# Token tiles in pairs: the setup of a one-layer hybrid block, with roots per pair, transposes as products with a diagonal, and scale and shift in place

## The chip, the cores and the metric

One core of one Trainium2 chip runs the whole program in one launch. The metric is the device time in microseconds (us) of that core, the median of several executions. The engines are named as the profile names them: PE (TensorE, with PEld for its weight loads), DVE (VectorE), ACT (ScalarE), POOL (GpSimd) and SP (the engine that only issues DMAs here).

## The reference, cut to what matters

All data is float32. SEQ is 512 latent tokens, CTX_LEN 256 context tokens, D_MODEL 1024. What the change touches is the first stage: the modulation vectors, the normalised and modulated tokens, and the input projection that reads them.

```python
def rmsnorm(x, g):
    y = x * lax.rsqrt(jnp.mean(x * x, axis=-1, keepdims=True) + EPS)
    return y * g

def modulate(x, shift, scale):
    return x * (1 + scale) + shift

mod_l = (silu(c) @ w_ada + b_ada)[:, None, :]          # c: (1, 1024), w_ada: (1024, 6144)
mod_c = silu(c_ctx) @ w_ada + b_ada
sh1_l, sc1_l, gt1_l, sh2_l, sc2_l, gt2_l = jnp.split(mod_l, 6, axis=-1)
sh1_c, sc1_c, *_ = jnp.split(mod_c, 6, axis=-1)
h_l = modulate(rmsnorm(x, g_pre_mix), sh1_l, sc1_l)    # 512 latent tokens
h_c = modulate(rmsnorm(ctx, g_pre_mix), sh1_c, sc1_c)  # 256 context tokens
mix_l, _ = token_mixer(h_l, h_c, w_in, ...)            # starts with h_l @ w_in and h_c @ w_in
x_lat = x + gt1_l * rmsnorm(mix_l, g_post_mix)
h2_l = modulate(rmsnorm(x_lat, g_pre_ffn), sh2_l, sc2_l)
out = x_lat + gt2_l * rmsnorm(peer(h2_l, ...), g_post_ffn)   # peer gathers 128 expert rows a token
```

## The kernel before, in words

The 512 latent and 256 context tokens are six tiles of 128 tokens (`NT` = 6; tiles 0 to 3 are latent, 4 and 5 context), each 128 partitions by 1024 in `xin`. The program is written engine by engine, one block each, and every engine runs its block in the order of the code. Semaphores join them. PSUM is used as a ring: the list `plan` names every PSUM tile in the order in which PE fills them, tile n lies in bank n mod 8, and `claim`, `filled`, `release`, `await_bank` and `await_read` take, fill, free and await them.

SP's block issues the loads of weights, one megabyte each, through a ring of four buffers (`wring`). The first eight are the columns of `w_ada` for the first shift and scale (called a0 to a7 below), then the columns of `w_in` follow (w0, w1, ...). A load waits until PE has used the buffer's contents of four loads before. The six token tiles of half a megabyte each (x0 to x5; x4 and x5 are context) are issued between them, one ahead of each of the loads a2 to a7.

The setup runs like this. PE multiplies the two conditioning vectors with a0 to a7 (`ada`, groups 0 to 3 of two loads each, L668). ACT waits for all six token tiles, sums their squares (L981), takes all six roots in one instruction (L984) and copies the four rows of PE's results to `mrow1` (L987). DVE inverts the roots (L1263) and scales the six tiles in place (L1265). PE transposes the 16 pieces of `mrow1` (L683) and then the 48 blocks of 128x128 of the scaled tokens (L692). DVE makes the shift and scale columns `mod1` (L1269 to L1273). Scale and shift are applied on the way out of PSUM, block by block, by ACT for the blocks 0 to 3 of each tile (L994) and by DVE for the blocks 4 to 7 (L1281). The result is `hTl` (latent, for each of the eight blocks k of the model dimension 2x256 tokens) and `hTc` (context, 256 tokens). Only when the last block has been read does PE begin the projection, `project_T` (L703): for each column tile `xl` a product over eight k of 512 columns, and for most of them `xc` of 256 columns.

POOL meanwhile does the rest of the modulation (`ada2`) by itself: its block waits until group 2 of the first half has been filled, loads a piece of `w_ada` by its own queue (L552), multiplies and folds it in four instructions (L565, L568, L570, L572), and so on for 16 pieces. PE sums each pair of them with ones (`ada_sum`, L711) after each pair of column tiles.

After the projection come the convolutions on DVE, the state-space scan, the output projection and, from about 590 us on, the expert stage, in which POOL issues 512 indirect DMAs (L645) of expert rows and DVE, ACT and PE work on the rows as they land.

## Time and profile before

| | |
|---|---|
| runs shown | 2028.49, 2029.11 and 2019.73 us; median 2028.49 us |
| the profiled execution | 2019.99 us, of which the span of the instructions is 2018.2 us |
| busy share of the span | PE 73%, DVE 74%, ACT 25%, POOL 44% |
| DMA | 647.28 MB, mean 321 GB/s; 555.78 MB of them by POOL's queue |

The rows of a timeline give the start of a run of like instructions, its length, the engine, the line, the operation with its tiles and shapes, the number, and in brackets how long the engine was idle before it and what released it. A float32 product on PE shows as two MATMUL records. The granted clock (PEclk) is the share of TensorE's full clock that the chip granted: 1.00 is 2.4 GHz and 0.50 is 1.2 GHz.

### The profile page before, as it was taken

Reading aid. Unit: us, or ns where it says so; the run is one execution under the profiler, and the core shown is the slowest. Engines: PE = TensorE matmul, PEld = TensorE weight load, DVE = VectorE, ACT = ScalarE, POOL = GpSimd, SP = SyncE. Lnnn points to the kernel's source line nnn. Section 1 sums busy time; section 2 is a strip of 40 time slices with the busy share of each in tenths; the row PEclk is TensorE's granted clock in tenths of the full one; section 3 lists DMA queues with packets and bytes.
Section 4 is the critical chain, followed back from the end, with each engine's and each line's share of the span. In section 5 each row is a group of like instructions: output and inputs, shape, how many; then the busy total and the mean of one; then the engine's idle time right before and its main releaser. Section 6 shows DMA issues by size and latency. Waiting matters only on the chain.

```text
span 2018.2 us, 15934 instructions
## 1 busy us (share of the span) xinstructions
PE 1480.0 (73%) x4648; PEld 877.0 (43%) x4648; DVE 1494.8 (74%) x2906; ACT 496.2 (25%) x1412; POOL 889.7 (44%) x658
## 2 busy tenths in 40 slices
PE   7799998988858787777787766767655554555554
PEld 3456786767745555444455433434311111111111
DVE  2555349766067878878887798779888898888876
ACT  2200120112122324322331333233322222222222
POOL 2567502221014534435343455445655554555553
PEclk9899799989968989999988878878878778777777
DMA  9224221113429999999999999999999999999997
GB/s 359 105 104 167 84 84 63 63 63 121 151 119 394 417 422 420 418 400 413 402 402 420 415 343 414 421 412 402 418 408 421 414 416 393 407 422 416 405 421 291
DMA packets 90604, 647.28 MB, mean 321 GB/s; under 512 B 10413, under 2 KB 10773, under 8 KB 12565
## 3 DMA queue, kind: packets, MB, share of 16 engines
q0 software_dynamic: 76448, 555.78, 67.6%
q1 hardware_dynamic: 13376, 90.25, 11.4%
q8 instruction: 38, 0.62, 0.1%
q14 instruction: 49, 0.40, 0.0%
q10 hardware_dynamic: 693, 0.23, 0.0%
HBM read 644.12 MB, written 2.10 MB: 320 GB/s over the span
## 4 chain that ended last, share of the span: by engine, by line
PE 34%; DMA 32%; DVE 19%; issue 8%; ACT 5%; POOL 2%; SPq 0%; DVEq 0%; POOLq 0%; ACTq 0%
DMA arena<-in_peer_uv,arena 31%; PE bank L703 11%; PE bank L949 9%; DVE arena L1674 6%; PE bank L888 4%; DVE arena L1689 3%; PE bank L919 2%; POOL arena L645 2%; PE bank L739 2%; ACT arena L1165 1%; ACT smalls L1170 1%; PE bank L729 1%; DVE arena L1265 1%; PE bank L832 1%; PE bank L818 1%
## 5 line engine op out<-in xcount | busy, mean ns | idle before, releaser
L645 POOL DMA_INDIRECT arena<-in_peer_uv,arena x512 | 700.0, 1367 | 812.7 <-DVE arena L1689 476.3
L949 PE MATMUL bank<-arena,smalls 128*128 128x512 f32 x1024 | 661.0, 780 | 455.3 <-ACT smalls L1170 455.1
L1674 DVE CUSTOM_DVE_ANT_0 arena<-arena 128x1024 f32<-128x1024 f32 x512 | 619.6, 1221 | 179.2 <-DMA arena<-in_peer_uv,arena 177.8
L949 PEld LDWEIGHTS bank<-arena,smalls 128*128 128x128 f32 x1024 | 217.8, 231 | 821.1 <-ACT smalls L1170 629.5
L1689 DVE SCALAR_TENSOR_TENSOR arena<-arena 128x1024 f32<-128x1024 f32 x252 | 322.0, 1278 | 31.8 <-ACT arena L1165 28.4
L703 PE MATMUL bank<-arena 128*128 128x256 f32 (+1 forms) x1216 | 337.8, 435 | 3.8 <-ACT arena L994 3.2
L1160 ACT ACTIVATE arena<-arena 128x2 f32<-128x2 f32 x256 | 52.1, 203 | 944.5 <-DVE arena L1674 944.4
L703 PEld LDWEIGHTS bank<-arena 128*128 128x128 f32 x1216 | 236.5, 196 | 106.1 <-issue 77.4
L1165 ACT ACTIVATE arena<-arena 128x1 f32<-128x1 f32 x512 | 122.9, 287 | 8.7
L919 PE MATMUL bank<-arena 128*128 128x256 f32 x512 | 122.4, 395 | 0.7 <-issue 0.7
L888 PE MATMUL bank<-arena 128*128 128x256 f32 x512 | 116.0, 385 | 1.6 <-DVE arena L1525 1.6
L919 PEld LDWEIGHTS bank<-arena 128*128 128x128 f32 x512 | 102.8, 202 | 28.8 <-issue 15.2
L888 PEld LDWEIGHTS bank<-arena 128*128 128x128 f32 x512 | 99.8, 195 | 25.5 <-issue 12.5
L1170 ACT ACTIVATE smalls<-ident,arena 128x128 f32<-128x128 f32 x256 | 102.8, 402 | 8.4
L565 POOL TENSOR_TENSOR arena<-arena,cs 128x2048 f32<-128x2048 f32 x16 | 57.7, 3607 | 54.3 <-PE bank L711 45.5
L1312 DVE TENSOR_SCALAR arena<-bank,early 128x512 f32<-128x512 f32 (+1 forms) x28 | 18.4, 692 | 83.4 <-PE bank L703 83.4
L1294 DVE SCALAR_TENSOR_TENSOR arena<-bank,early,arena 128x496 f32<-128x496 f32 (+1 forms) x112 | 62.5, 620 | 0.6
L739 PE MATMUL bank<-arena 128*128 128x256 f32 x256 | 60.9, 398 | 0.0
L739 PEld LDWEIGHTS bank<-arena 128*128 128x128 f32 x256 | 51.7, 203 | 10.9 <-issue 3.6
L588 POOL TENSOR_TENSOR arena<-arena 128x256 f32<-128x256 f32 x7 | 5.4, 776 | 97.1 <-DVE arena L1426 97.1
L1000 ACT ACTIVATE arena<-arena 128x512 f32<-128x512 f32 x16 | 10.1, 630 | 149.2 <-DVE arena L1294 149.2
L1532 DVE TENSOR_TENSOR arena<-bank,arena 128x512 f32<-128x512 f32 x8 | 5.5, 687 | 54.6 <-ACT arena L1090 54.6
(241 smaller groups left out, 1333.5 us busy)
## 6 DMA issues: line engine op xcount, KB each, us to landing
arena<-in_w_in SPq DMA_DIRECT2D x40, 1024.0 KB, 6.6
arena<-in_w_ada POOLq DMA_DIRECT2D x16, 1024.0 KB, 5.1
arena<-in_w_out SPq DMA_DIRECT2D x16, 1024.0 KB, 7.2
arena<-in_peer_w_q SPq DMA_DIRECT2D x16, 1024.0 KB, 9.1
arena<-in_w_ada SPq DMA_DIRECT2D x8, 1024.0 KB, 9.9
arena<-in_peer_uv,arena POOLq DMA_INDIRECT x512, 9.1
arena<-in_x SPq DMA_DIRECT2D x4, 512.0 KB, 11.4
out<-arena SPq DMA_DIRECT2D x4, 512.0 KB, 8.4
```

Of the source, the lines that this page charges most:

```text
L565: nc.gpsimd.tensor_tensor(w, w, cs[:, 0, :].unsqueeze(2).to_broadcast([P, KD, WCOL]), ALU.mult).then_inc(s_ak, 1)
L645: nc.gpsimd.indirect_dma_start(gslot[n % NGS], None, uv_tab[0], bass.IndirectOffsetOnAxis(eid[t % 2][:, k:k + 1], 0)).then_inc(s_gsl[n % N ...
L703: last = mm(dst, w[:, k, j * P:(j + 1) * P], hT(k), start=(k == 0), stop=(k == KD - 1))
L739: last = mm(ps[:, i * WCOL:(i + 1) * WCOL], hT_tile(halves[half][i], k), w[:, k, :], start=(k == 0), stop=(k == KD - 1))
L888: last = mm(ps[:, i * WCOL:(i + 1) * WCOL], src[:, k, i * P:(i + 1) * P], w[:, k, :], start=(k == 0), stop=(k == KD - 1))
L919: last = mm(ps[:, i * WCOL:(i + 1) * WCOL], h2T[:, m % NA, k, :], w[:, k, :], start=(k == 0), stop=(k == KD - 1))
L949: last = mm(acc[h][:, :], diag[:, j % NDG], row_v(n)[:, h * 512:(h + 1) * 512], start=(i == 0), stop=(i == BT - 1))
L1165: A(wexp[:, k + i:k + i + 1], gate[t % 2][:, k + i:k + i + 1], ACT.Copy, scale=gelu[:, k + i:k + i + 1]).then_inc(s_wexp, 1)
L1170: A(diag[:, j % NDG], ident[:], ACT.Copy, scale=wexp[:, k + 1:k + 2]).then_inc(s_diag, 1)
L1294: return V.scalar_tensor_tensor(out=d, in0=s, scalar=w, in1=d, op0=ALU.mult, op1=ALU.add)
L1674: V.tensor_tensor_reduce(row_u(n), row_u(n), h2[t], 1.0, 0.0, ALU.mult, ALU.add, dots[:, k:k + 1]).then_inc(s_dot, 1)
L1689: V.scalar_tensor_tensor(out=vacc, in0=row_v(n), scalar=w, in1=vacc, op0=ALU.mult, op1=ALU.add).then_inc(s_vadd, 1)
```

## The change

Six things change, all of them in the setup.

1. SP issues the token tiles in pairs: x0 and x1 ahead of a2, x2 and x3 ahead of a3, x4 and x5 ahead of a4, with a semaphore for each tile.
2. ACT takes squares, root and the following steps for a pair of tiles at a time, and DVE inverts the roots of a pair.
3. The tokens are no longer scaled on DVE (L1265 is gone). ACT makes for each tile a diagonal matrix of its inverse roots (`rdiag`), and PE multiplies each block of tokens with it, which transposes and scales at once: a product in place of a transpose.
4. PE does the pairs between the groups of `ada`, and transposes the rows of `mrow1` in four pieces (`ada_T`) in place of one.
5. ACT and DVE copy the transposed tokens out of PSUM as they come, half a tile (128x512) at a time, without scale and shift. DVE makes `mod1` in four pieces (`mod_piece`).
6. When `mod1` is there, scale and shift are applied in place on `hTl` and `hTc`: ACT the even k, DVE the odd k, four instructions of 512 columns and four of 256 on each. The first `xl` and `xc` wait for their operands k by k.

```diff
-    plan = ["rowsA", ("ada1", 0), "rowsB"] + [("ada1", g) for g in range(1, 4)] + ["ada1T"]
-    plan += [("hT", m, h) for m in range(NT) for h in range(2)]
+    SETUP = ["rowsA", ("ada1", 0), "rowsB", ("hT", 0), ("hT", 1), ("ada1", 1), ("ada1T", 0), ("hT", 2), ("hT", 3),
+             ("ada1", 2), ("ada1T", 1), ("hT", 4), ("hT", 5), ("ada1", 3), ("ada1T", 2), ("ada1T", 3)]
+    plan = []
+    for step in SETUP:
+        plan += [(*step, h) for h in range(2)] if step[0] == "hT" else [step]
...
-                if 2 <= n < 2 + NT:
-                    m = n - 2
+                for m in {2: (0, 1), 3: (2, 3), 4: (4, 5)}.get(n, ()):
                     src = x[0, m * P:(m + 1) * P] if m < LT else ctx_in[0, (m - LT) * P:(m - LT + 1) * P]
-                    sp.dma_start(xin[:, m], src).then_inc(s_x, 16)
+                    sp.dma_start(xin[:, m], src).then_inc(s_x[m], 16)
...
-            pe.wait_ge(s_cs, 1)
-            for g in range(4):
-                ada(("ada1", g), 2 * g, lambda k: cs[:, :, k], 2)
-                if g == 0:
-                    pe.wait_ge(s_rowsb, 16)
-                    filled(tr(claim("rowsB")[:, 0:nB], rowB[0:nB, :], ident[0:nB, 0:nB]), "rowsB")
-            ps = claim("ada1T")
-            await_read(pe, ("ada1", 3))
-            for j in range(2 * KD):
-                last = tr(ps[:, 2 * j:2 * j + 2], mrow1[0:2, j * P:(j + 1) * P], ident[0:2, 0:2])
-            filled(last, "ada1T")
-            for m in range(NT):
-                pe.wait_ge(s_xn, m + 1)
+            def ada_T(g):
+                ps = claim(("ada1T", g))
+                await_read(pe, ("ada1", g))
+                for j in range(4 * g, 4 * g + 4):
+                    last = tr(ps[:, 2 * (j % 4):2 * (j % 4) + 2], mrow1[0:2, j * P:(j + 1) * P], ident[0:2, 0:2])
+                filled(last, ("ada1T", g))
+            def normed_T(m):
+                pe.wait_ge(s_rdiag, m + 1)
+                pe.wait_ge(s_x[m], 16)
                 for h in range(2):
                     ps = claim(("hT", m, h))
                     for k in range(4):
-                        last = tr(ps[:, k * P:(k + 1) * P], xin[:, m, (4 * h + k) * P:(4 * h + k + 1) * P], ident[:])
+                        last = mm(ps[:, k * P:(k + 1) * P], xin[:, m, (4 * h + k) * P:(4 * h + k + 1) * P], rdiag[:, m],
+                                  start=True, stop=True)
                     filled(last, ("hT", m, h))
-            await_read(pe, ("hT", NT - 1, 0))
-            await_read(pe, ("hT", NT - 1, 1))
+            pe.wait_ge(s_cs, 1)
+            for step in SETUP[1:]:
+                if step == "rowsB":
+                    pe.wait_ge(s_rowsb, 16)
+                    filled(tr(claim("rowsB")[:, 0:nB], rowB[0:nB, :], ident[0:nB, 0:nB]), "rowsB")
+                elif step[0] == "ada1":
+                    ada(step, 2 * step[1], lambda k: cs[:, :, k], 2)
+                elif step[0] == "ada1T":
+                    ada_T(step[1])
+                else:
+                    normed_T(step[1])
...
+                    if name in (("xl", 0), ("xc", 0)):
+                        pe.wait_ge(s_hmod[k % 2], k // 2 + 1 + KD // 2 * (name[0] == "xc"))
...
-            act.wait_ge(s_x, NT * 16)
-            for m in range(NT):
-                A(junk[:, m], xin[:, m], ACT.Square, accum_out=ssum[:, m:m + 1]).then_inc(s_ss, 1)
-            act.wait_ge(s_ss, NT)
             act.wait_ge(s_dti, 1)
-            A(rstd[:], ssum[:], ACT.Sqrt, bias=epsc[:, 0:1], scale=1.0 / D).then_inc(s_sqrt, 1)
-            for g in range(4):
+            def modulation_row(g):
                 ps = await_bank(act, ("ada1", g))
                 release(A(mrow1[0:2, g * 512:(g + 1) * 512], ps[0:2, :], ACT.Copy), ("ada1", g))
+            for pair in range(NT // 2):
+                ms = (2 * pair, 2 * pair + 1)
+                for m in ms:
+                    act.wait_ge(s_x[m], 16)
+                    A(junk[:, m], xin[:, m], ACT.Square, accum_out=ssum[:, m:m + 1]).then_inc(s_ss, 1)
+                act.wait_ge(s_ss, 2 * pair + 2)
+                A(rstd[:, ms[0]:ms[1] + 1], ssum[:, ms[0]:ms[1] + 1], ACT.Sqrt, bias=epsc[:, 0:1],
+                  scale=1.0 / D).then_inc(s_sqrt, 1)
+                act.wait_ge(s_const, 1)
+                act.wait_ge(s_rstd, pair + 1)
+                for m in ms:
+                    A(rdiag[:, m], ident[:], ACT.Copy, scale=rstd[:, m:m + 1]).then_inc(s_rdiag, 1)
+                modulation_row(pair)
+                for m in ms:
+                    ps = await_bank(act, ("hT", m, 0))
+                    release(A(hT_tiles(m, 0), ps[:, :].rearrange("p (k t) -> p k t", k=4), ACT.Copy), ("hT", m, 0))
+            modulation_row(3)
             act.wait_ge(s_mod1, 1)
             for m in range(NT):
-                v = 0 if m < LT else 1
-                ps = await_bank(act, ("hT", m, 0))
-                for k in range(4):
-                    last = A(hT_tile(m, k), ps[:, k * P:(k + 1) * P], ACT.Identity,
-                             bias=mod1[:, k, v:v + 1], scale=mod1[:, KD + k, v:v + 1])
-                release(last, ("hT", m, 0))
+                await_read(act, ("hT", m, 1))
+            for v, h in enumerate((hTl, hTc)):
+                for k in range(0, KD, 2):
+                    view = h[:, :, k, :] if v == 0 else h[:, k, :]
+                    A(view, view, ACT.Identity, bias=mod1[:, k, v:v + 1],
+                      scale=mod1[:, KD + k, v:v + 1]).then_inc(s_hmod[0], 1)
...
-            dve.wait_ge(s_sqrt, 1)
-            link(V.reciprocal(rstd[:], rstd[:]))
+            bplus = modr
+            link(V.tensor_scalar(bplus[:, 0:KD], colB[:, B_BA + KD:B_BA + 2 * KD], 1.0, None, ALU.add))
+            def mod_piece(g):
+                ps = await_bank(dve, ("ada1T", g))
+                js = slice(4 * g, 4 * g + 4)
+                b = colB[:, B_BA + 4 * g:B_BA + 4 * g + 4] if g < 2 else bplus[:, 4 * g - KD:4 * g - KD + 4]
+                read_link(V.tensor_tensor(mod1[:, js], ps[:, 0:8].rearrange("p (j v) -> p j v", v=2),
+                                          b.unsqueeze(2).to_broadcast([P, 4, 2]), ALU.add), ("ada1T", g))
+                if g >= 2:
+                    lo = B_GPM + 4 * g - KD
+                    link(V.tensor_tensor(mod1[:, js], mod1[:, js],
+                                         colB[:, lo:lo + 4].unsqueeze(2).to_broadcast([P, 4, 2]), ALU.mult))
+            for pair in range(NT // 2):
+                cols = slice(2 * pair, 2 * pair + 2)
+                dve.wait_ge(s_sqrt, pair + 1)
+                V.reciprocal(rstd[:, cols], rstd[:, cols]).then_inc(s_rstd, 1)
+                if pair:
+                    mod_piece(pair - 1)
+                for m in (2 * pair, 2 * pair + 1):
+                    ps = await_bank(dve, ("hT", m, 1))
+                    release(V.tensor_copy(hT_tiles(m, 1), ps[:, :].rearrange("p (k t) -> p k t", k=4)), ("hT", m, 1))
+            mod_piece(2)
+            mod_piece(3)
+            V.sem_inc(s_mod1, 1)
             for m in range(NT):
-                V.tensor_scalar(xin[:, m], xin[:, m], rstd[:, m:m + 1], None, ALU.mult).then_inc(s_xn, 1)
-            ps = await_bank(dve, "ada1T")
-            read_link(V.tensor_tensor(mod1[:], ps[:, 0:4 * KD].rearrange("p (j v) -> p j v", v=2),
-                                      colB[:, B_BA:B_BA + 2 * KD].unsqueeze(2).to_broadcast([P, 2 * KD, 2]),
-                                      ALU.add), "ada1T")
-            link(V.tensor_scalar(mod1[:, KD:], mod1[:, KD:], 1.0, None, ALU.add))
-            V.tensor_tensor(mod1[:, KD:], mod1[:, KD:],
-                            colB[:, B_GPM:B_GPM + KD].unsqueeze(2).to_broadcast([P, KD, 2]),
-                            ALU.mult).then_inc(s_mod1, 1)
-            dve.wait_ge(s_mod1, 1)
-            for m in range(NT):
-                v = 0 if m < LT else 1
-                ps = await_bank(dve, ("hT", m, 1))
-                for k in range(4):
-                    last = V.tensor_scalar(hT_tile(m, 4 + k), ps[:, k * P:(k + 1) * P],
-                                           mod1[:, KD + 4 + k, v:v + 1], mod1[:, 4 + k, v:v + 1], ALU.mult, ALU.add)
-                release(last, ("hT", m, 1))
+                await_read(dve, ("hT", m, 0))
+            for v, h in enumerate((hTl, hTc)):
+                for k in range(1, KD, 2):
+                    view = h[:, :, k, :] if v == 0 else h[:, k, :]
+                    V.tensor_scalar(view, view, mod1[:, KD + k, v:v + 1], mod1[:, k, v:v + 1],
+                                    ALU.mult, ALU.add).then_inc(s_hmod[1], 1)
```

The order on PE at the start of the program, before. L668 is `ada`, L679 turns the small vectors, L683 the transposes of `mrow1`, L692 those of the tokens, L703 the projection.

```order
L668 MATMUL bank<-arena,cs 2x256 x16
L679 MATMUL bank<-ident,arena 128x104
L668 MATMUL bank<-arena,cs 2x256 x48
L683 MATMUL bank<-ident,arena 128x2 x16
L692 MATMUL bank<-ident,arena 128x128 x48
L703 MATMUL bank<-arena 128x512 x8
L703 MATMUL bank<-arena 128x256 x8
```

The same place now, from behind the first group of `ada` on: L707 is the small vectors, L678 is `ada`, L699 the products of tokens with a diagonal, L689 the pieces of `mrow1`, L723 the projection.

```order
L707 MATMUL bank<-ident,arena 128x104
L699 MATMUL bank<-arena 128x128 x16
L678 MATMUL bank<-arena,cs 2x256 x16
L689 MATMUL bank<-ident,arena 128x2 x4
L699 MATMUL bank<-arena 128x128 x16
L678 MATMUL bank<-arena,cs 2x256 x16
L689 MATMUL bank<-ident,arena 128x2 x4
L699 MATMUL bank<-arena 128x128 x16
L678 MATMUL bank<-arena,cs 2x256 x16
L689 MATMUL bank<-ident,arena 128x2 x8
L723 MATMUL bank<-arena 128x512 x8
L723 MATMUL bank<-arena 128x256 x8
```

The 48 token blocks have moved from behind `ada` to between its groups, 16 after each of the first three, and only eight small transposes stand between the last group and the projection.

The order on DVE, before, from the inverse roots (L1263) to the first convolution (L1312).

```order
L1263 RECIPROCAL rstd<-rstd 128x6
L1265 TENSOR_SCALAR arena<-arena,rstd 128x1024 x6
L1269 TENSOR_TENSOR mod<-bank,early 128x32
L1272 TENSOR_SCALAR mod<-mod 128x16
L1273 TENSOR_TENSOR mod<-mod,early 128x16
L1281 TENSOR_SCALAR arena<-bank,mod 128x128 x24
L1312 TENSOR_SCALAR arena<-bank,early 128x512
```

And now: L1313 inverts a pair of roots (the first of its three stands just ahead), L1318 copies half tiles out of PSUM, L1303 and L1307 are `mod_piece`, L1327 is the scale and shift in place, L1357 the first convolution.

```order
L1303 TENSOR_TENSOR mod<-bank,early 128x8
L1318 COPY arena<-bank 128x4x128 x2
L1313 RECIPROCAL rstd<-rstd 128x2
L1303 TENSOR_TENSOR mod<-bank,early 128x8
L1318 COPY arena<-bank 128x4x128 x2
L1303 TENSOR_TENSOR mod<-bank,modr 128x8
L1307 TENSOR_TENSOR mod<-mod,early 128x8
L1303 TENSOR_TENSOR mod<-bank,modr 128x8
L1307 TENSOR_TENSOR mod<-mod,early 128x8
L1327 TENSOR_SCALAR arena<-arena,mod 128x2x256 x4
L1327 TENSOR_SCALAR arena<-arena,mod 128x256 x4
L1357 TENSOR_SCALAR arena<-bank,early 128x512
```

The six instructions of 1024 columns at L1265 and the 24 from PSUM at L1281 are gone. Eight that read and write SBUF, L1327, stand directly ahead of the convolutions, behind the last piece of `mod1`.

## Rows read from the trace of the kernel before

**Rows 1.** The page: shares of the chain that ended last, by engine

```profile
PE 34%; DMA 32%; DVE 19%; issue 8%; ACT 5%; POOL 2%; SPq 0%; DVEq 0%; POOLq 0%; ACTq 0%
```

**Rows 2.** Timeline: start us, us, engine line op, tiles, idle before

```profile
6.84 9.04 PE L668 MATMUL bank<-arena,cs 128*2 128x256 f32 x32 [3.42 <-DMA arena<-in_w_ada]
...
16.06 17.43 PE L668 MATMUL bank<-arena,cs 128*2 128x256 f32 x80
...
31.82 1.06 ACT L981 ACTIVATE arena<-arena 128x1024 f32<-128x1024 f32 x1 [26.85 <-DMA arena<-in_ctx]
...
34.32 3.62 PE L668 MATMUL bank<-arena,cs 128*2 128x256 f32 x16 [0.83 <-DMA arena<-in_w_ada]
...
38.17 1.28 ACT L984 ACT_TABLE_LOAD   x1
...
39.67 2.00 ACT L987 ACTIVATE arena<-bank 2x512 f32<-2x512 f32 x4
...
40.10 16.97 DVE L1265 TENSOR_SCALAR arena<-arena,rstd 128x1024 f32<-128x1024 f32 x6
...
41.73 1.86 PE L683 MATMUL bank<-ident,arena 2*128 2x2 f32 x16 [3.79 <-ACT arena L987]
...
57.21 1.02 DVE L1272 TENSOR_SCALAR mod<-mod 128x16 f32<-128x16 f32 x1
...
58.27 0.17 DVE L1273 TENSOR_TENSOR mod<-mod,early 128x16 f32<-128x16 f32 x1
...
58.48 8.49 ACT L994 ACTIVATE arena<-bank,mod 128x128 f32<-128x128 f32 x24 [16.80 <-DVE mod L1273]
...
67.03 44.16 PE L703 MATMUL bank<-arena 128*128 128x512 f32 x128 [3.25 <-ACT arena L994]
...
80.34 1.26 DVE L1312 TENSOR_SCALAR arena<-bank,early 128x512 f32<-128x512 f32 x2 [14.12 <-PE bank L703]
```

**Rows 3.** Windows: stretch, its us, busy of each engine, granted clock, DMA

```profile
16.00:33.00 17.00, 17.00 (x80) 6.72 (x80) 0.27 (x1) 1.19 (x3) 1.28 (x2) 1.00 1.02 419
...
41.70:44.20 2.50, 1.86 (x16) 1.78 (x16) 2.50 (x2) 0.00 (x0) 2.42 (x2) 0.50 1.01 419
...
67.00:72.30 5.30, 5.28 (x6) 2.19 (x7) 0.00 (x0) 1.27 (x1) 4.90 (x4) 0.50 0.42 136
72.30:80.00 7.70, 7.70 (x27) 4.91 (x26) 0.00 (x0) 0.00 (x0) 5.58 (x5) 1.00 0.20 61
...
326.00:331.00 5.00, 2.67 (x14) 1.60 (x12) 4.76 (x8) 0.00 (x0) 4.17 (x7) 1.00 0.02 7
```

**Rows 4.** The chain: 32 products of 128x128, as 64 records

```profile
483.21 7.25 PE bank L860 x64
```

**Rows 5.** Token tile x0 alone: its issue on SP and time to landing

```profile
L520 SPq DMA_DIRECT2D arena<-in_x x1: 432/432/432, 2.2 to 2.2; - x1
...
DMA to landing us min/median/max: 9.8/9.8/9.8
```

**Rows 6.** Timeline of POOL in the setup

```profile
30.35 1.28 POOL L552 DMA_DIRECT2D arena<-in_w_ada  x2 [27.64 <-PE bank L668]
...
40.08 3.60 POOL L565 TENSOR_TENSOR arena<-arena,cs 128x2048 f32<-128x2048 f32 x1 [8.45 <-DMA arena<-in_w_ada]
43.76 2.68 POOL L568 TENSOR_TENSOR arena<-arena 128x1024 f32<-128x1024 f32 x1
...
50.16 3.61 POOL L565 TENSOR_TENSOR arena<-arena,cs 128x2048 f32<-128x2048 f32 x1
```

**Rows 7.** The page, DMA issues: number, KB each, median us to landing

```profile
arena<-in_w_ada POOLq DMA_DIRECT2D x16, 1024.0 KB, 5.1
```

**Rows 8.** Line L1265: min/median/max ns, first and last start

```profile
L1265 DVE TENSOR_SCALAR arena<-arena,rstd x6: 1212/2830/4611, 40.1 to 54.3; 128x1024 f32<-128x1024 f32 x6
```

**Rows 9.** Groups by line: count, busy us, mean ns, idle before

```profile
L1686 DVE TENSOR_SCALAR arena<-arena 128x1024 f32<-128x1024 f32 x4 | 3.0, 752 | 3.0 <-ACT arena L1165 2.8
...
L1170 ACT ACTIVATE smalls<-ident,arena 128x128 f32<-128x128 f32 x256 | 102.8, 402 | 8.4
```

More of the change, by code:

```diff
@@ L392, in build @@
         s_rowsb = sem("late_vector_rows_loaded")
[L393 removed]
+        s_rows, s_vec, s_x = sem("vector_rows_loaded"), sem("row_vectors_loaded"), [sem(f"tokens{m}_loaded") for m in range(NT)]
         s_w = [sem(f"weights{i}_loaded") for i in range(WRING)]
```

9 lines of the change are left out of this document (7 added, 2 removed).

## The prediction

> **What bounds the kernel now.** The page's chain comes first: PE and DMA hold about a third each [rows 1], and by place the chain is PE's until the expert stage. Where the change sits, the timeline says more [rows 2]. PE has work for `ada` from 6.84 us, runs it without a gap from 16.06 to 33.49 and ends the last part at 34.32 + 3.62 = 37.94. ACT idles 26.85 us until the last token tile lands at 31.8, because it waits for all six, and its roots come only after six squares. The setup then becomes a chain on DVE: L1265 holds it from 40.10 to 57.07, the modulation columns come behind it because DVE works in order, ACT has waited 16.80 us for them when it starts at 58.48, and the projection begins at 67.03, 29.1 us after the last `ada` product. In that stretch PE's granted clock is 0.50, and so it stays for the first 5.3 us of the projection; at 72.3 it is 1.00 [rows 3]. From there PE is busy without a gap, so what the projection gains at its start goes down the chain: its first tangible mark is the first convolution on DVE, which starts at 80.34 when the first `xl` and `xc` are full [rows 2].
>
> **The change, step by step.** First the supply. x0 lands 9.8 us after its issue at 2.2, at 12.0 [rows 5]. In the stretch after it the DMA engines move 419 GB/s [rows 3], so a megabyte takes 2.5 us and a token tile 1.25 us. In the new order x1 lands near 13.3, a2 15.8, x2 and x3 18.3, a3 20.8, x4 and x5 23.3, a4 25.8, and a5 to a7 near 28.3, 30.8 and 33.3.
>
> The first pair: squares of x1 from 13.3. Six squares took from 31.82 to the table load at 38.17, so 1.06 each and 6.35 in all with their reads, and two end near 14.6. The table load is 1.28, root and inverse together 40.10 - 39.45 = 0.65 [rows 2], a diagonal 0.40 [rows 9]: ready at 17.0. PE is free at 16.1, so it waits 0.9 us.
>
> Then PE is the bound. The 80 records of `ada` took 17.43 us, less 0.3 for the small transpose among them: a group of 32 records is 6.85 us [rows 2]. A product of 128x128 has a near twin in L860, 32 of them in 7.25 us, 0.227 each [rows 4], so the 16 of a pair are 3.63 us, all 48 are 10.9 us. The transposes they replace stood in the stretch from 37.94 to 67.03, which goes away as a whole. The tiny transposes are 16 in 1.86 us at the half clock [rows 2, 3], so four are at most 0.47; I take 0.4. From 17.0: 3.63 + 6.85 + 0.4 (27.9), the same again (38.8), then 3.63 + 6.85: the last `ada` group ends at 49.3. Every load has landed 3 us or more before PE wants it (a2 at 20.7, a4 at 31.5, a6 at 42.4). ACT and DVE have a group of `ada`, 6.85 us, to prepare each further pair and to empty the banks; ACT's part is two squares 2.1, root and inverse 0.65, two diagonals 0.8, and its two copies stand ahead of it. That fits, with some 2 us left.
>
> Behind 49.3: one row copy, 2.00/4 = 0.5, the last four transposes 0.4, two short DVE instructions of 0.17 and some hand-overs: `mod1` at 50.8. The first in-place piece on ACT is 0.7 (L994 takes 8.49/24 = 0.35 for 128 columns, and 384 more at the rate of L981, 1024 in 1.06, add at most 0.4), so the projection starts near 51.5. It then runs warm: between 49.3 and 51.5 PE has its small transposes and no idle as long as the 3.79 us after which the clock was seen at 0.50, and a stretch with idles up to about 2 us stayed at 1.00 [rows 2, 3]. Before, the first 5.3 us at half clock did 2.65 us of work. Undisturbed the first convolution would come (67.03 - 51.5) + 2.65 = 18.2 us earlier.
>
> Now what is added. The eight instructions of L1327 on DVE read and write SBUF with POOL at work, as L1265 did. L1265 takes 16.97 us for six, 2.83 each, against 0.752 for the same shape at L1686, alone [rows 2, 8, 9]. In those 17 us POOL completes six instructions too: four in the cycle from 40.08 to 50.16, L565 to 53.77, and L568, at 2.68, to about 56.5 [rows 6]; and the longest of DVE's, 4.61, is L565's 3.6 and a little. One DVE instruction passes for each one of POOL's. The Trainium skill, page "SBUF — State Buffer", section "Who interferes with whom", says why: the two engines share a port pair as an exclusive lock, held for a whole instruction; the trace agrees (1.21 to 4.61 us at L1265 [rows 8]).
>
> When does POOL start? Its loads wait for `ada` group 2, which ends at 38.4 in place of about 30.3 [rows 6]. The first product began 9.7 us after the issue, beside other loads in flight [rows 6]; the median landing is 5.1 [rows 7]. With one or two loads beside it I take 7, between the two. So POOL multiplies from about 45.4, and DVE's eight, from 50.8, meet it. POOL's four instructions and its issue make a cycle of 10.1 us (40.08 to 50.16). Eight passes are two cycles, less the piece of the first that is over, less what slips through between L572 and the next issue: the last of the eight ends between 64 and 69. PE needs the odd k at 52.4, 54.1, 55.8 and 57.5 for `xl`, which the first four passes (end near 55 to 59) delay by 0 to 2 us, and the last odd k of `xc` at about 61.3. Undisturbed `xc` ends at 61.8; with the eight it ends between 64.4 and 69.4, a loss of 2.6 to 7.6. I take 5. That leaves 18.2 - 5 = 13.
>
> POOL's own shift costs nothing: its sums are wanted at the end of the second pair of column tiles, near 95, and the first is ready two cycles after 45.4, at 66. The new rings of banks and SP's later loads are hidden in the same way: w0 is issued near 35 and wanted at 51.5. Cover gone, w0 would have to come 10 us late to be felt.
>
> **The sum.** Against the profiled execution: 2019.99 - 13 = 2007. That execution lies 8.5 us below the median of the runs shown, and one of the three runs lies as low. Against the median it is 2028.5 - 13 = 2015.5, and I forecast 2015. A change of 0.5%, 10 us, is about what a measurement of this kernel can tell from none.
>
> **Rivals.** (a) The forecast: a gain of 10 to 16 us, 48%.
>
> (b) The in-place pieces hardly wait: POOL's loads come late (first product at 50 or later) or the short pieces slip through its gaps. Then 16 to 19 us come off: 2010 to 2012 by the median. For it: DVE's pieces are half or a quarter of L1265's length. Against: the order of L1265's starts, one a POOL instruction. 20%.
>
> (c) More is lost on the same spot: the eight take the full 2.83 each (22.6 us, to 73.4, `xc` at 73.8, 12 lost of the 18), or PE idles over 3 us for the last odd k and the clock falls, as after the 3.79 us [rows 2], which costs 2.65 more. A gain of 3 to 10: 2019 to 2025. For it: the mean at L1265. 17%. Here belongs what the same section of the Trainium skill says of two-input instructions: a DVE instruction with two SBUF inputs contends with POOL's reads too. By it the last multiply of `mod_piece`, L1307, would wait for a POOL instruction, at most 3.6 us by L565 [rows 6]. The nearest row, L1273, took 0.17 at 58.27, but it fell between two of POOL's, so no row here decides; I put 0 to 3.6 into this case.
>
> (d) The change does what it says at the start and the end does not move, since the expert stage, a third of the chain as DMA [rows 1], takes it up. Against: POOL issues the first gathers when PE's chain lets it, so the stage should start earlier as a whole. A spread of 9 us between runs can hide part too. 0 to 5 us, 8%.
>
> (e) Slower than before: the mechanism is the same lock, at its worst. The eight begin at 50.8, and the first convolution comes no earlier than before once the last of them ends at 79.5, which is 3.6 us a piece; above that it is slower. At 4.61, the longest seen, the last ends at 87.7, 8 us later than before: 2037 by the median. It needs every piece to meet POOL's longest instruction, and only one in four is that. Together with everything else that could go wrong 7%.
>
> **Numbers.** Faster by over 0.5% are (a) and (b), 0.68. Slower by over 0.5% is most of (e), 0.05. The rest, (c), (d) and what (e) leaves, is within, 0.27. The range goes from the full 18 us and a run of the low kind in the median, 2001, to a gain of 4, 2024.5. The likeliest case alone is 2012 to 2019.
>
> **What would show it.** The last `ada` group ends near 49.3 and the projection starts near 51.5; clock 1.00 from 17 to 52; L699 at 0.23 us a product; L1327 with a mean near 2 us against 0.4 alone, and its ends just behind the ends of POOL's instructions; first convolution (L1357) near 67; POOL's first gather earlier by as much as the convolution, about 13; nothing longer or shorter behind. Wrong would be: a PE idle of more than 1 us for diagonals in the second and third pair, half clock inside the setup, or a shift at the convolution that is gone by the first gather.

## The result and the profile after

The changed kernel takes 2010.21 us (median of 11 runs, 2004.28 to 2012.75), the kernel before 2022.52 us beside it (11 runs, 2017.41 to 2031.64). The ratio is 0.9926, with a 95% interval from 0.9907 to 0.9944: 0.74% faster, some 15 us (11 to 19 by the interval; the means of the two sets of runs lie 15.1 us apart, the medians 12.3). The profiled execution took 2006.53 us with a span of 2004.8 us, 13.4 us less than the one of before.

The timeline of the setup in the changed kernel, in answer to [rows 2]:

```profile
6.82 9.73 PE L678 MATMUL bank<-arena,cs 128*2 128x256 f32 x32 [3.43 <-DMA arena<-in_w_ada]
12.14 1.06 ACT L1009 ACTIVATE arena<-arena 128x1024 f32<-128x1024 f32 x1 [7.04 <-DMA arena<-in_x]
...
17.34 0.17 DVE L1313 RECIPROCAL rstd<-rstd 128x2 f32<-128x2 f32 x1
17.60 0.69 ACT L1016 ACTIVATE arena<-ident,rstd 128x128 f32<-128x128 f32 x2 [1.44 <-DVE rstd L1313]
18.05 3.84 PE L699 MATMUL bank<-arena 128*128 128x128 f32 x32 [1.26 <-ACT arena L1016]
...
44.03 7.07 PE L678 MATMUL bank<-arena,cs 128*2 128x256 f32 x32
...
47.34 3.60 POOL L575 TENSOR_TENSOR arena<-arena,cs 128x2048 f32<-128x2048 f32 x1 [5.75 <-DMA arena<-in_w_ada]
...
51.02 2.34 POOL L578 TENSOR_TENSOR arena<-arena 128x1024 f32<-128x1024 f32 x1
...
51.48 0.17 DVE L1303 TENSOR_TENSOR mod<-bank,modr 128x8 f32<-128x8 f32 x1 [6.64 <-PE bank L689]
51.68 1.71 DVE L1307 TENSOR_TENSOR mod<-mod,early 128x8 f32<-128x8 f32 x1
...
53.44 1.26 POOL L580 TENSOR_TENSOR arena<-arena 128x512 f32<-128x512 f32 x1
53.62 1.10 DVE L1307 TENSOR_TENSOR mod<-mod,early 128x8 f32<-128x8 f32 x1
...
55.14 10.40 DVE L1327 TENSOR_SCALAR arena<-arena,mod 128x512 f32<-128x512 f32 x8 [0.41 <-DVE mod L1307]
55.77 29.43 PE L723 MATMUL bank<-arena 128*128 128x512 f32 x79 [3.53 <-ACT arena L1028]
...
68.56 1.26 DVE L1357 TENSOR_SCALAR arena<-bank,early 128x512 f32<-128x512 f32 x2 [3.02 <-PE bank L723]
```

The last `ada` group now ends 13 us later than before, at 51.0, because the products of the pairs stand between the groups, and yet the projection starts 11.3 us earlier, since nothing of DVE's long stretch is left behind it. Read the rows of POOL from 51.02 on and those of L1307 together: the first multiply of `mod_piece` ends at 53.39, just behind POOL's L578 at 53.36, the second at 54.72, just behind L580 at 54.70. A multiply of eight columns, 0.17 us when alone (e1), waits for POOL twice and makes 2.8 us. L1303 just ahead of it, of the same size but with one input in PSUM, takes 0.17 inside the same L578. I call such a wait, of one engine for the end of the other's instruction, the lock. PE idles 3.53 us, of which 1.52 remain when POOL is away (e1). The windows of the same kernel, in answer to [rows 3], show the granted clock as the third number from the end:

```profile
16.00:49.00 33.00, 31.74 (x196) 19.01 (x195) 5.42 (x13) 12.21 (x26) 2.94 (x3) 1.00 0.86 337
...
52.00:56.00 4.00, 0.47 (x5) 0.41 (x5) 3.52 (x5) 1.18 (x2) 3.55 (x4) 0.65 0.76 270
56.00:60.00 4.00, 4.00 (x5) 1.59 (x6) 4.00 (x2) 3.98 (x8) 3.98 (x2) 0.50 0.66 242
60.00:64.00 4.00, 4.00 (x11) 1.74 (x10) 4.00 (x3) 1.01 (x1) 3.78 (x3) 1.00 0.05 20
```

PE is at full clock through the whole interleaved setup, falls to half in the hand-over and does the first 4.3 us of the projection at half clock. The first convolution starts 11.8 us earlier than before. I use its start as the mark of the setup below, since everything ahead of it differs between the kernels and nearly nothing behind it does.

### The profile page after: what moved, and what is told of

The parts are those of the page before. It is cut to its first block, busy times and chain, and to the rows that moved or that the text cites. A ratio compares the mean times of both kernels' runs of the same rounds, so it can differ in the third digit from the quotient of the medians.

```text
span 2004.8 us, 16036 instructions
## 1 busy us (share of the span) xinstructions
PE 1481.8 (74%) x4696; PEld 875.0 (44%) x4696; DVE 1488.7 (74%) x2896; ACT 499.4 (25%) x1410; POOL 885.1 (44%) x658
## 4 chain that ended last, share of the span: by engine, by line
PE 36%; DMA 32%; DVE 17%; issue 8%; ACT 4%; POOL 2%; POOLq 0%; DVEq 0%; SPq 0%; ACTq 0%
DMA arena<-in_peer_uv,arena 32%; PE bank L723 11%; PE bank L969 9%; DVE arena L1719 6%; PE bank L908 3%; DVE arena L1734 3%; PE bank L939 3%; POOL arena L655 2%; PE bank L759 2%; PE bank L678 2%; ACT smalls L1203 1%; ACT arena L1198 1%; PE bank L749 1%; PE bank L852 1%; PE bank L838 1%
## 5 line engine op out<-in xcount | busy, mean ns | idle before, releaser
L723 PE MATMUL bank<-arena 128*128 128x256 f32 (+1 forms) x1216 | 338.4, 436 | 4.1 <-ACT arena L1028 3.5
L723 PEld LDWEIGHTS bank<-arena 128*128 128x128 f32 x1216 | 237.2, 197 | 106.9 <-issue 80.4
L908 PEld LDWEIGHTS bank<-arena 128*128 128x128 f32 x512 | 100.0, 196 | 25.5 <-issue 12.3
L575 POOL TENSOR_TENSOR arena<-arena,cs 128x2048 f32<-128x2048 f32 x16 | 57.7, 3608 | 34.0 <-PE bank L731 28.0
L1357 DVE TENSOR_SCALAR arena<-bank,early 128x512 f32<-128x512 f32 (+1 forms) x28 | 18.4, 692 | 72.3 <-PE bank L723 72.3
L759 PEld LDWEIGHTS bank<-arena 128*128 128x128 f32 x256 | 51.7, 203 | 11.8 <-issue 4.5
```

The lines of the kernel that those rows point to most:

```text
L575: nc.gpsimd.tensor_tensor(w, w, cs[:, 0, :].unsqueeze(2).to_broadcast([P, KD, WCOL]), ALU.mult).then_inc(s_ak, 1)
L723: last = mm(dst, w[:, k, j * P:(j + 1) * P], hT(k), start=(k == 0), stop=(k == KD - 1))
L759: last = mm(ps[:, i * WCOL:(i + 1) * WCOL], hT_tile(halves[half][i], k), w[:, k, :], start=(k == 0), stop=(k == KD - 1))
L908: last = mm(ps[:, i * WCOL:(i + 1) * WCOL], src[:, k, i * P:(i + 1) * P], w[:, k, :], start=(k == 0), stop=(k == KD - 1))
```

## The experiments

The mark is the start of the first convolution, C; each comes from one profile. e1 to e4 have one timed run each (2004.65, 2014.65, 2009.22 and 2012.29 us, the kernel before 2025.21 beside them). Repeated runs of one kernel lie up to 16 us apart, so these four are read by their marks alone.

**e1: POOL starts later, in the changed kernel**

```diff
-            await_filled(pool, ("ada1", 2))
+            await_filled(pool, ("ada1T", 3))
             load_ada(0)
```

> The changed kernel with one edit: POOL starts its loads when the last piece of mod1 has been turned (ada1T 3), not when ada group 2 is full, so that none of its instructions run while DVE makes mod1 and scales in place. Mark: the start of the first convolution, 68.56 us in the changed kernel's trace. Theory A (the way from the last ada group to the first xl is the cost: two multiplies of mod_piece wait 1.5 and 0.9 us for POOL, PE idles 3.53 us for it and its clock falls to 0.50, worth 2.4 us): both multiplies take 0.17 us, mod1 is ready 2.5 us earlier, the granted clock stays 1.00, convolution near 63.7. Rival B (the clock falls because of the kind of work in this stretch, not because of the idle time): 2.5 us earlier only, near 66.1, clock still 0.50. Rival C (POOL's sums are late instead): PE waits in ada_sum by several us near 95 us.

C is 63.61, against 63.7 expected. The timeline of the hand-over, with `mod1` made without a wait, then the in-place pieces and PE's idle time:

```profile
51.72 0.17 DVE L1307 TENSOR_TENSOR mod<-mod,early 128x8 f32<-128x8 f32 x1
...
52.30 3.21 DVE L1327 TENSOR_SCALAR arena<-arena,mod 128x512 f32<-128x512 f32 x8 [0.41 <-DVE mod L1307]
52.94 19.37 PE L723 MATMUL bank<-arena 128*128 128x512 f32 x57 [1.52 <-ACT arena L1028]
```

The eight in-place instructions take 3.21 us in place of 10.40, the idle is 1.52 in place of 3.53, and the clock was 1.00 from 50.3 to 57. POOL's sums, 11 us later, were not waited for. The projection starts 2.8 us earlier than in the changed kernel; of that 0.8 is an earlier first `ada` group, and 2.0 is the wait of the two multiplies. From the projection's start to C it is 10.67 us, against 12.79 in the changed kernel.

**e2: both multiplies read PSUM, POOL as in the changed kernel**

```diff
-                read_link(V.tensor_tensor(mod1[:, js], ps[:, 0:8]..., b..., ALU.add), ("ada1T", g))
-                if g >= 2:
-                    link(V.tensor_tensor(mod1[:, js], mod1[:, js], colB[:, lo:lo + 4]..., ALU.mult))
+                if g >= 2:
+                    link(V.tensor_tensor(ps[:, 8:16]..., ps[:, 0:8]..., b..., ALU.add))
+                    read_link(V.tensor_tensor(mod1[:, js], ps[:, 8:16]..., colB[:, lo:lo + 4]..., ALU.mult),
+                              ("ada1T", g))
```

> The changed kernel with one edit: the sum of mod_piece 2 and 3 is written to PSUM and multiplied from there, so that each of the two instructions has one input in SBUF only; POOL runs as in the changed kernel. Theory A: the multiplies take under 0.25 us beside POOL's instructions, mod1 2.5 us earlier, idle of PE about 1 us, clock 1.00, convolution 63.7 if the in-place pieces don't hold PE. Rival D (the step of the prediction: in-place pieces on DVE wait for POOL and hold PE, hidden in the changed kernel only because PE ran at half clock): they now start inside POOL's first pieces and PE waits 1 to 5 us for the odd k, convolution 64.7 to 68.7. If the multiply still waits, the two-inputs rule is wrong and the convolution stays near 68.5.

C is 66.95: rival D, within its 64.7 to 68.7. The timeline shows the multiply (L1310 here) running inside POOL's first instruction of 3.60 us at 48.47, unhindered, and then PE stopping for DVE three times:

```profile
51.18 0.17 DVE L1310 TENSOR_TENSOR mod<-bank,early 128x8 f32<-128x8 f32 x1
...
52.64 13.39 DVE L1330 TENSOR_SCALAR arena<-arena,mod 128x512 f32<-128x512 f32 x8 [0.41 <-DVE mod L1310]
53.28 1.10 PE L723 MATMUL bank<-arena 128*128 128x512 f32 x2 [1.53 <-ACT arena L1028]
...
54.84 7.82 PE L723 MATMUL bank<-arena 128*128 128x512 f32 x20 [0.46 <-DVE arena L1330]
...
63.93 1.13 PE L723 MATMUL bank<-arena 128*128 128x256 f32 x4 [1.28 <-DVE arena L1330]
...
65.28 7.14 PE L723 MATMUL bank<-arena 128*128 128x256 f32 x19 [0.22 <-DVE arena L1330]
```

So both locks are real: one input in SBUF frees the multiply, and the in-place pieces hold PE once `mod1` is early and the clock stays up. C at 66.95 against 63.61 in e1 prices what is left of POOL's overlap, the in-place pieces, at 3.3 us, less 0.3 for its later setup. (PE's idle times in brackets add up to 1.96 us only, since the ends of its records are modelled; from the projection's start to C it is 13.67 us against 10.67 in e1.)

**e3: fourteen unused products in PE's idle time**

```diff
+            ps = claim(("xl", 0))
+            for n in range(14):
+                mm(ps[:, 0:P], ident[:], ident[:], start=True, stop=True)
```

> The changed kernel with 14 products of ident with ident behind the last small transposes, into the bank that the first xl then overwrites; they compute nothing that is used. They only fill PE's idle 3.53 us. Theory A: the clock stays 1.00 through the hand-over, the projection starts at 55.8 as before the edit, the convolution comes 2.4 us earlier, near 66.2, unless DVE's in-place pieces hold PE once it is fast (rival D: up to 68.5, with waits for L1327 in the trace). Rival B: the clock falls anyway, 68.6.

The clock stayed at 1.00 from 50 to 70, as theory A had it, but C is 67.63: of the 2.4 us hoped for 0.9 came, and 0.4 of that is an earlier projection (55.38). PE then waited for L1330 as in e2, 0.79 us at 63.75 and 0.21 at 65.09, and between 60 and 64 was busy for only 3.21 us of 4. The half clock of the changed kernel and the lock of its in-place pieces hide each other: take one away and the other shows.

**e4: transposes in place of products**

```diff
-                        last = mm(ps[:, k * P:(k + 1) * P], xin[...], rdiag[:, m], start=True, stop=True)
+                        last = tr(ps[:, k * P:(k + 1) * P], xin[...], ident[:])
```

> The changed kernel with transposes of the raw tokens in place of the products with the diagonal: the inverse root is left out of the result, the diagonals are still made. It prices the products. In the changed kernel a pair takes 3.78 us; 48 transposes took 5.4 us elsewhere, 0.11 each, so a pair is 1.8 and the three are 6.0 us shorter. Theory A: last ada group ends near 45, convolution near 62.6. Rival E: ACT's preparation of the next pair (squares, root, diagonals) or a load is late instead, PE waits for the second or third pair and less than 4 us come off, 64.5 or later. Rival F: transposes don't keep the clock up and it falls inside the setup: half clock in ada, later than 66.

This version leaves the inverse root out of its result and serves only to price the products. A pair is 1.97 us in place of 3.84, and the last `ada` group ends at 45.04 in place of 51.03: the 48 products cost 5.6 us more than transposes. C is 63.88, 4.7 earlier. Theory A's 62.6 is missed by 1.3, since POOL started earlier too and the two multiplies took 1.33 and 2.18 us beside it, with PE idle for 4.22 and half clock behind it (0.50 from 51 to 55). PE waited for no second or third pair, and the clock was 1.00 from 16 to 45, transposes included, so E and F fall.

**e5: the order of the token loads alone, in the kernel before**

```diff
-                if 2 <= n < 2 + NT:
-                    m = n - 2
+                for m in {2: (0, 1), 3: (2, 3), 4: (4, 5)}.get(n, ()):
```

> The kernel before with one part of the change: SP issues the six token tiles in pairs ahead of a2, a3 and a4, nothing else. Mark: first convolution, 80.34 before and 68.56 in the changed kernel. The last token tile lands near 23.5 in place of 31.8, so the squares end near 30 and the root near 31.5. DVE then scales the six tiles at 31.7 to 36.5 while POOL has no multiply yet (0.75 us each against 2.83). ada ends near 38, the rows are turned by 40.3. Theory A (POOL's lock on DVE in the hand-over is what is paid): L1272 and L1273, SBUF to SBUF, wait for POOL's L565 and L568, mod1 near 44 to 46.5, the drain of the tokens 8.5 us, projection near 53 to 55.5 at half clock, convolution 66 to 69: the order of the loads alone gives as much as the whole change. Rival G (the products, the pairs and the in-place step are what gives it): the convolution stays at 75 or later.

C is 64.69 and the ratio 0.9926 (0.9901 to 0.9951): this one part of the change, in the old kernel, gives as much as the whole in the time and more at the mark (15.7 us against 11.8). Its timeline shows why, with L1264 the scaling on DVE that was L1265:

```profile
23.52 1.06 ACT L980 ACTIVATE arena<-arena 128x1024 f32<-128x1024 f32 x1 [18.32 <-DMA arena<-in_ctx]
...
31.81 4.14 DVE L1264 TENSOR_SCALAR arena<-arena,rstd 128x1024 f32<-128x1024 f32 x6
...
41.75 5.46 PE L691 MATMUL bank<-ident,arena 128*128 128x128 f32 x48
...
42.29 0.17 DVE L1272 TENSOR_TENSOR mod<-mod,early 128x16 f32<-128x16 f32 x1
42.51 8.48 ACT L993 ACTIVATE arena<-bank,mod 128x128 f32<-128x128 f32 x24 [1.88 <-DVE mod L1272]
...
43.92 3.60 POOL L564 TENSOR_TENSOR arena<-arena,cs 128x2048 f32<-128x2048 f32 x1 [9.17 <-DMA arena<-in_w_ada]
```

The squares start 8.3 us earlier, so the scaling is over before POOL's first multiply and takes 4.14 us in place of 16.97, and `mod1` is made ahead of it too. I had expected the lock to catch `mod1` here (44 to 46.5); it missed it by 1.5 us, which is why C beat the 66 to 69. Rival G falls.

**e6: POOL's later start alone, in the kernel before**

```diff
-            await_filled(pool, ("ada1", 2))
+            await_filled(pool, "ada1T")
```

> The kernel before with one edit that is no part of the change: POOL waits for the turned rows of mrow1 before it loads, so that its multiplies begin some 10 us later. L1265 then runs alone: six at about 0.75 us, 40.1 to 44.7 in place of 57.1, and L1272 and L1273 take 0.2 each. Theory A: mod1 near 45.2, drain 8.5 us, projection near 53.8, half clock at its start, convolution near 67, time 11 to 14 us under before, as much as the whole change. Rival G: the lock is only a small part of L1265's 17 us (under a third), convolution at 76 or later.

L1265 takes 4.07 us for its six, C is 66.47, and the ratio is 0.9951 (0.9932 to 0.997). So 12.9 of L1265's 16.97 us were the lock. One line, with nothing computed otherwise, moves the mark by 13.9 us, more than the whole change does (11.8). In the time it reads as less, with intervals that overlap.

**e7: both, in the kernel before**

> The kernel before with both edits: token tiles in pairs, POOL's start behind the turned rows. Theory A: scaling done before ada ends at 38, rows turned by 40.3, mod1 near 41, drain 8.5 us, projection near 49.7, convolution near 62.6 at half clock start, 60.2 if the clock stays up; 17 to 20 us under before by the marks. Rival C (POOL's sums now late): PE waits in ada_sum near 90 us. Rival H (the drain block by block is what is left): whatever the clock, the projection starts 8.5 us behind mod1, which the in-place step of the change has not (0.9 us there).

C is 61.83, the ratio 0.9918 (0.9891 to 0.9945). Rival H holds as well: the drain from PSUM block by block takes 8.49 us, and the projection starts 8.6 us behind `mod1`. Scale and shift in place make that 1.0 in the changed kernel. No run has this part alone, so its 7.6 us are a comparison of two kernels and not an experiment.

**e8: a version from the parts that paid**

```diff
 (e1, and)
-                    A(rdiag[:, m], ident[:], ACT.Copy, scale=rstd[:, m:m + 1]).then_inc(s_rdiag, 1)
+                    V.tensor_scalar(xin[:, m], xin[:, m], rstd[:, m:m + 1], None, ALU.mult).then_inc(s_xn, 1)
...
-                        last = mm(ps[:, k * P:(k + 1) * P], xin[...], rdiag[:, m], start=True, stop=True)
+                        last = tr(ps[:, k * P:(k + 1) * P], xin[...], ident[:])
```

> A version put together from what the runs show: the changed kernel with POOL's late start (as e1), with DVE scaling the token tiles pair by pair (alone, 0.75 us each, since POOL is idle then) and PE turning them by transposes in place of products with a diagonal. Theory A: a pair is 1.9 us on PE in place of 3.78, last ada group ends near 45.2, idle of PE 1.5 us, clock 1.00, projection near 47.2, convolution near 58, which is 22 us earlier than before and 5.5 earlier than e1. Rival E: DVE's scaling of a pair (1.5 us more than the diagonals) or ACT makes PE wait for each pair, up to 3 us lost, convolution 59 to 61. The whole time, 0.5% to 1.2% under before: the shift at the first gather is 22 plus or minus 5, since the clock in the narrow products near 215 us varies by some 2.5 us between runs.

The projection starts at 48.48 and C is 60.85, the earliest of all, but 2.9 later than expected. 1.3 of it is the setup (first pair at 18.38, last `ada` group to 45.7), the rest the clock: its windows show a fall in the middle of the first `xl`, with an idle of only 1.52 us ahead.

```profile
45.70:48.40 2.70, 0.82 (x9) 0.64 (x8) 1.23 (x6) 1.47 (x3) 1.13 (x2) 1.00 0.81 270
...
50.00:52.00 2.00, 2.00 (x4) 0.92 (x3) 1.05 (x4) 2.00 (x5) 0.00 (x0) 0.50 1.00 385
```

The ratio is 0.9916 (0.9895 to 0.9937), median 2006.72 against 2026.20 of the kernel before beside it. It beats the kernel before; against the changed kernel and e7 the intervals overlap, and I claim no more than that its mark is 7.7 us ahead of the changed kernel's.

**e9 to e12: does the shift arrive, and does the clock repeat?**

e9 is e1 again, e10 the kernel before, e11 the changed kernel, e12 e7 again; none has an edit of its own. They were made because e5, e7 and e8 differ more at C than in the time.

> The kernel of e1 again, now timed. By the marks it is 4.95 us ahead of the changed kernel at the first convolution and 5.3 at the first gather. If what is won ahead of the gathers arrives at the end (theory A): ratio to before 0.990, median near 2005. If the expert stage takes part of it up (rival J; e7 and e8, ahead by 6.7 and 7.7 us at the convolution, were only about 4 ahead in the time): 2007 to 2008, and the stretch from the first gather to the first drain of products, 392.9 us in e1, is over 394.

The ratio is 0.9931 (0.9904 to 0.9958), median 2008.92. C is 64.32, and from the first gather to the first drain of products it took 393.3 us: neither number of rival J (over 394) nor the 0.990 of theory A; the timing alone doesn't decide. Nor does it show e1's edit to be worth anything in the whole time, against 0.9926 for the changed kernel. In this profile C is 4.2 us ahead of the changed kernel's first one, but the first gather (572.57) only 0.4, since from C to the gather it took 508.3 us here and 504.4 there; the same program took 504.1 in e1.

> The kernel before, unchanged, for a second profile: it tells how far the stretches behind the setup differ between two executions of one program. First profile: convolution to first gather 508.3 us, first gather to the first drain of products 389.7, from there to the last drain 1029.3. If the stage takes up what comes earlier (rival J) the 389.7 comes again, below the 392.8 to 399.8 of the kernels that start it earlier. If it is a spread between executions (theory K), it lies anywhere in 390 to 400.

That does. The same program, profiled twice, took 389.7 us from the first gather to the first drain once and 400.5 the other time, so the 389.7 is no property of the kernel that starts its gathers latest. The first gather and the first drain (L1177) of the second profile:

```profile
586.32 1.01 POOL L645 DMA_INDIRECT arena<-in_peer_uv,arena  x1 [104.88 <-DVE arena L1650]
...
L1177 ACT ACTIVATE arena<-bank x2: 597/597/597, 986.8 to 987.6; 128x512 f32<-128x512 f32 x2
```

> The changed kernel, unchanged, for a second profile. First profile: idle of PE ahead of the projection 3.53 us, clock 0.50 there, convolution 68.56, convolution to first gather 504.4, gather to first drain 392.8. Theory K: the stretch from gather to drain differs by 2 us or more from 392.8. The two multiplies of mod_piece wait again for POOL, together 2 to 3 us (theory A); if POOL's start differs by a microsecond, their waits differ and their sum stays. Convolution 66 to 69.

C is 68.56 again, the two multiplies take 1.68 and 1.10 us, PE idles 3.50 us and the clock falls again. That C is the same to the last digit is chance: the projection starts 0.95 us earlier, at 54.82, and the half clock lasts until 61.0 in place of 60.1. Gather to drain is 399.6 against 392.8, so the span is 2012.7 against 2004.8, nearly 8 us apart with the same C.

e10 and e11 are also a second pair of before and after. It reads a shift of 12.4 us at the convolution, 12.3 at the first gather, 13.1 at the first drain and 14.1 at the end.

> The kernel of e7, unchanged, for a second profile. PE's idle of 3.84 us left the clock at 1.00 there, where 3.53 to 4.22 us in the changed kernel and e4 took it to 0.50. If the length of the idle alone decides, it must come out as 1.00 again with a convolution at 61.8; if not (theory L: the same idle falls or doesn't from one execution to the next), 61.8 or up to 2.7 later. Gather to first drain was 399.8; theory K: below 398 this time.

C is 64.18 against 61.83 in e7, with the projection starting at the same time, 51.01 here and 51.13 there, after the same idle of 3.84 us. The clock makes the difference. First the windows of e7, then those of e12:

```profile
46.00:51.00 5.00, 1.29 (x12) 1.05 (x10) 4.78 (x15) 5.00 (x15) 3.31 (x1) 1.00 0.67 280
51.00:53.00 2.00, 1.87 (x5) 0.92 (x6) 0.00 (x0) 1.36 (x2) 1.92 (x2) 1.00 0.04 8
```

```profile
46.00:51.00 5.00, 1.17 (x11) 0.93 (x9) 4.66 (x15) 4.98 (x16) 3.01 (x1) 0.82 0.66 274
51.00:53.00 2.00, 1.99 (x3) 0.96 (x4) 0.00 (x0) 1.26 (x1) 1.92 (x2) 0.50 0.03 8
```

Over all 14 profiles, C lies between 60.85 and 80.95. From C to the first gather it takes 503.8 to 508.5 us, in clusters near 504, 505.4 and 508.3; from there to the first drain 389.7 to 400.5; from there to the end 1038.9 to 1045.6. None of the three goes with C (correlations of -0.01, -0.13 and -0.34 over the 14), so rival J has nothing left for it. How much of the shift arrives is known less well: a straight line through the 14 gives 0.83 us of span for one us of C, with a 95% interval of 0.47 to 1.2. The two pairs of before and after (13.4 and 14.1 us at the end for 11.8 and 12.4 at C) speak for all of it. That a small part of it is taken up stays possible under a spread between executions of some 10 us.

## Why the prediction was right, and where it was not

**The whole.** 2015 us was forecast with a range of 2001 to 2024.5, 2010.21 was measured; a gain of 13 was forecast, 0.74% or some 15 us by the ratio, 11.8 at the mark. The case that came is (a). The 5 us between 2015 and 2010.21 are the start and not the gain: I counted from the median of three runs, 2028.49, and eleven give 2022.52. That the gain came out close is in part luck: several terms were wrong, and what they missed nearly made up for the one that did not come, as the steps show.

**The supply: right.** The first squares started at 12.14 against 12.0 for x0's landing; PE waited for no load behind its first.

**The setup on PE: right in kind, 1.7 us short.** The last group ended near 51.0, not 49.3. The first pair began at 18.05, not 17.0. The first `ada` group ended 0.7 later than before: its records came every 0.43 us until 12.3 (before, until 11.0) and every 0.22 behind that, though the granted clock reads 1.00 in both traces. In e11, the same program, that change came at 9.9. And the first inverse root stood on DVE behind the copy of the small vectors (L1313 at 17.34), an order that I had read and not priced. A pair was 3.77 in the chain, not 3.63, and a group 7.0, not 6.85. For the group I had misread the rows: I took 0.3 off for a small transpose among the 80 records, but it stands ahead of them, and 17.43/80 x 32 is 6.97. Its row in the kernel before:

```profile
15.82 0.31 PE L679 MATMUL bank<-ident,arena 104*128 104x104 f32 x1
```

ACT was never late for the second and third pair.

**The hand-over: the step that failed.** "`mod1` at 50.8" was 54.7. Of the 3.9 us, 1.7 is the above; the other 2.2 are, but for 0.2, the two multiplies of L1307: in e1, where they don't wait, `mod1` comes 1.7 us behind the last `ada` group, in the changed kernel 3.7. I had put this under rival (c), with L1273's 0.17 us as the nearest row, though that row fell between two of POOL's instructions. The rule of the Trainium skill that I cited there ("SBUF — State Buffer", "Who interferes with whom"), on a second input in SBUF, was the right one: e1 (POOL away) and e2 (the second input in PSUM) both bring the multiply to 0.17.

**"It then runs warm": wrong.** It ran at half clock for 4.3 us, 2.1 us lost. My own times left an idle of some 1.3 us (50.2 to 51.5); the wait of the two multiplies, 2.0, made it 3.53. That the idle is what took the clock down fits e1 and e3, where it stayed at 1.00 with the idle cut or filled, but e7, e8 and e12 show that its length alone doesn't decide (last section).

**The loss at L1327, 5 us: the mechanism right, the place wrong.** One DVE instruction did wait for one of POOL's, up to 4.16 us, and the eight took 10.40 us. The line in the changed kernel:

```profile
L1327 DVE TENSOR_SCALAR arena<-arena,mod x8: 401/766/4160, 55.1 to 65.1; 128x512 f32<-128x512 f32 x4, 128x256 f32<-128x256 f32 x4
```

But the mean of the eight was 1.3 us, not near 2: they began late enough in POOL's cycle, at 55.14, for two to pass by 56.24, ahead of the next L575 at 56.42. They took 10.40 us where the prediction had 13 to 18 from 50.8. And PE, at half clock, asked for the odd k later than they came. Its cost was nothing here and 3 us in e2. So the sum of what I took off, 5, stands against 6.4 measured (1.7 + 2.2 + 0.4 + 2.1, the 0.4 being the first piece on ACT), with none of it where I had put it.

**POOL's own shift costs nothing: right.** In e1 it starts 11 us later still, and PE does not wait for its sums.

**The shift arrives at the end: right as far as the spread lets it be seen**, by the two pairs and the 14 profiles. In the first pair of profiles the shift read 11.8 at the convolution, 15.6 at the first gather, 12.5 at the first drain and 13.4 at the end; e10 and e11 show that the last two carry 8 to 9 us of difference between executions of one program, and the first gather 1.1 and 2.3.

**Rival (e)** asked for 3.6 us a piece. One piece took 4.16, the mean was 1.3, and nothing came near that case.

**What the change is made of.** What the old kernel lost in its setup was mostly POOL's lock on DVE, 12.9 of L1265's 16.97 us. The loads in pairs alone (e5) escape it, as does POOL's later start (e6). The products with the diagonal cost 5.6 us over transposes and buy the removal of L1265, which costs 4.1 when it runs alone and lies beside other work. Scale and shift in place save 7.6 us of drain, by comparison of kernels. And the change brings two new meetings with POOL. The old kernel with its two small edits (e7 and e12, C at 61.83 and 64.18) stands level with the changed kernel whose POOL starts late (e1 and e9, 63.61 and 64.32).

## What to carry to other kernels

When a DVE instruction takes several times what the same shape takes elsewhere, lay its end beside the ends of GpSimd's instructions before moving the work: here a wait moved by one line on POOL, or loads ordered otherwise, gave what a rewrite of the setup gave. Price short instructions on the critical hand-over as if the longest GpSimd instruction could stand ahead of them, unless they take an input from PSUM: here such instructions took 0.17 us in the middle of POOL's, while those that read SBUF alone waited, with two inputs (L1307) and with one (L1265, L1272, L1327). And in a kernel whose long stage is bound by gathers, judge a setup by a mark right behind it and use repeated profiles for the rest: two executions of one program differed by 11 us there. Even the mark is not free of it: the same program gave 61.83 and 64.18 (e7, e12), by the clock alone.

## What the runs showed of the hardware

A multiply of 128x8 with both inputs in SBUF waited for GpSimd (it took 1.71 and 1.10 us, again 1.68 and 1.10), and with one of them in PSUM did not (0.17 inside a GpSimd multiply of 3.60). The Trainium skill, "SBUF — State Buffer", "Who interferes with whom", has this rule; the traces agree.

The wait seems to go the other way too when DVE's instruction stands first. At 314.38 us in the changed kernel DVE's L1452, a multiply of 128x512 with both inputs in SBUF, took its usual 0.69 us, and POOL's L621, which began at 314.49, took 1.48 us, where 28 of its 32 take 1.03 to 1.18.

The length of PE's idle does not alone decide whether the granted clock falls: 3.84 us left it at 1.00 once and took it to 0.50 in another execution of the same program, 1.52 us left it at 1.00 in e1 and e9 and was followed by 0.50 in e8, some 1 us into the projection. What does decide was not settled.

The stretch of 96 narrow products (128x32) behind the projection runs with PE busy throughout and yet falls to 0.50 for most of it. The changed kernel's windows there:

```profile
221.00:226.00 5.00, 5.00 (x25) 5.00 (x25) 0.00 (x0) 0.00 (x0) 0.39 (x1) 0.50 0.00 0
226.00:231.50 5.50, 5.50 (x27) 5.50 (x28) 0.00 (x0) 0.00 (x0) 0.00 (x0) 0.50 0.01 3
231.50:240.00 8.50, 8.50 (x31) 7.32 (x31) 4.19 (x15) 4.80 (x6) 0.00 (x0) 0.65 0.00 0
```

It took 16.1 to 18.9 us in the 14 profiles, whatever the kernel; how long the full clock lasted at its start makes the difference (until near 221 here, until 218 in e11). It is one of the two steps between the clusters of the way from C to the first gather: the four profiles near 504 have 16.1 to 16.7 us here, the ten others 18.3 to 18.9. The other step, from 505.4 to 508.3, lies behind it: from its end to the first gather it is 340.0 to 340.3 us in the three profiles near 505.4 and 342.5 to 343.1 in those near 508.3. What makes that one was not followed.
